# A gated recurrence whose tile outputs and norm stand between its levels

## The chip, the cores and the metric

One core of a Trainium2 chip. The metric is the device time of one execution in microseconds; of the kernel before it is the median of three executions.

## The reference

Two decoder layers for a prompt of 1024 tokens and 64 sample tokens (8 sequences of 8). In each layer one input projection feeds three groups of heads: a short gated convolution, a gated linear recurrence (HGRN2), and sparse attention with a top-k selection; behind them an output projection, cross attention and an MLP. The change is in the recurrence, four heads with a 64 × 64 state each:

```python
sig = jax.nn.sigmoid(g_f)
f = lb_l + (1.0 - lb_l) * sig
kk = (1.0 - lb_l) * (1.0 - sig)
b = jnp.cumsum(log(f))                       # within a chunk
inter = (q * exp(b)) @ S
att[t, s] = sum_k q[t, k] * exp(b[t, k] - b[s, k]) * kk[s, k]     # s <= t
o = inter + att @ v
S_new = exp(bC) * S + (kk * exp(bC - b)).T @ v
o = o * rsqrt(mean(o ** 2) + LN_EPS) * hg_norm * sigmoid(g_g)
```

## The kernel before, in words

The host loop runs over two layers; each layer is a row of blocks, and `mixer_block` (L731) is the second. All five engines have their own program in it, and semaphores order them; there is no planner.

Tokens lie in columns: nine tiles t of 128 columns (the last has the 64 sample tokens), four heads h = 2c + hh, so that a tensor of shape (128, 2, 1088) holds head (c, hh) in the 64 partitions of hh.

*Projections.* PE computes twelve feature chunks (`feat`, L848) and 27 token tiles (`tok`, L858). Last come two chunks of the forget gate GF, nine tiles of the values GI and two chunks of the output gate GG. ACT copies them out of PSUM in that order (L1043 to L1055). Meanwhile DVE runs the top-k selection (L1247 to L1256), and POOL the rotations and the convolution.

*Preparation.* ACT takes the sigmoid of GF (L1047). POOL zeroes the score tiles (L1175), makes KK and the gate f (L1179 to L1185); ACT takes the logarithm (L1053), DVE the running sum BB within each tile (L1261) and, after the last projection, the differences to the tile's end, KH (L1269). ACT then takes two exponentials of 2176 columns, E0 and KH (L1057, L1059), and DVE multiplies QT = GQ · E0 and KH = KK · KH (L1302, L1303), after level 2 of group 0.

*Levels.* The decays within a tile are handled by halving: seven levels, for halves of m = 64, 32, ..., 1 columns, and level 0 for the diagonal. The tiles are worked in three groups of three (`HG_GROUPS`). For each level POOL computes four differences (`diff`, L1195: two chunks c, two halves), ACT one exponential of all of it (L1066), and POOL four products with KK and GQ (`mult`, L1212); the result lies in one of three buffers GL. PE then computes for each tile four small products, one per head (`heads_att`, L904), into one of two pairs of PSUM banks, and DVE copies the level's positions into the score tile `att` by two masked copies of two heads each (L1292). `att` has four slots, so a group must be output before the next group's level 0.

*Tile outputs.* After a group's eight levels PE does for each of its tiles (`tile_out`, L918): the turn of KH (L924), then for each head the product of values and scores (L936) and at once the product of state and QT into the same place (L940), then four products for the state's update (L958). ACT copies the turned KH (L1075) and the output into YT (L1079); DVE updates the state (L1314). The last tile has eight states per head (L948), and its update (L967) waits for POOL, which spreads V for one head at a time (L1232).

*Norm.* After all nine tiles: square (ACT, L1083), sum over each head by a product with ones (PE, L999), scaling with eps, logarithm and exponential (ACT, L1086, L1090, L1091), six instructions on DVE (L1337 to L1339), the product with the gate (POOL, L1238, L1241), and the last product (DVE, L1341). The next block, `attend_block`, starts when all engines and the output DMAs are through.

## Time and profile before

| | us |
|---|---|
| median of three executions | 4632.27 |
| lowest, highest | 4630.41, 4634.08 |
| the profiled execution | 4633.46 |
| its span | 4631.7 |

Busy shares of the span are PE 86%, DVE 44%, POOL 26%, ACT 23%; the mean granted clock of PE is 0.881 of 2.4 GHz. The profile is one execution; its stages can be cut out by time. A row of a timeline has the start and the length of one or several like instructions, the engine, the line, what is written and read, and in brackets how long the engine was idle before and for whom. In rows of PE each fp32 product stands as two records.

### The profile page before, as it was taken

What the parts mean: (1) busy time and instruction counts of PE and PEld (TensorE: products, weight loads), DVE (VectorE), ACT (ScalarE), POOL (GpSimd) and SP (SyncE); (2) the same over time, 40 slices, a digit from 0 to 9 for tenths busy, and PEclk for the clock granted to TensorE, in tenths of its full rate; (3) what the DMA queues carried; (4) which work ended last, traced back from release to release, by engine and by line L of the source; (5) the groups of instructions that cost most, each with busy time, mean ns of one, the idle gap of its engine ahead of it and who ended that gap; (6) DMA issues with size and microseconds to landing.
All of it is one profiled execution on the core that took longest, in us unless ns stands there. A gap on an engine that the chain in (4) does not pass through costs nothing. (4 is left out here: it accounts for less than half of the span.)

```text
span 4631.7 us, 50440 instructions
## 1 busy us (share of the span) xinstructions
PE 3964.4 (86%) x19150; PEld 2720.5 (59%) x19150; DVE 2021.8 (44%) x4111; ACT 1085.5 (23%) x1948; POOL 1215.4 (26%) x1115
## 2 busy tenths in 40 slices
PE   6899886869786999999579998777798879999994
PEld 4344553424455888898444455443344558988883
DVE  5799225412133333333667983263131333333335
ACT  3201224412132112121331112253121321211212
POOL 2016642222123121121220275413030222112112
PEclk8899857879897999999779997588798879999997
DMA  4011002370202111111021100024502021111100
GB/s 139 31 42 39 5 1 78 110 242 5 82 19 73 37 36 54 36 41 41 0 88 37 53 12 5 6 74 165 192 0 82 19 73 37 54 36 36 54 27 38
DMA packets 143022, 254.97 MB, mean 55 GB/s; under 512 B 24577, under 2 KB 76162, under 8 KB 142594
## 3 DMA queue, kind: packets, MB, share of 16 engines
q1 hardware_dynamic: 130562, 215.00, 13.7%
q0 software_dynamic: 12288, 37.76, 2.4%
q8 instruction: 98, 1.61, 0.2%
q14 instruction: 74, 0.61, 0.0%
HBM read 231.31 MB, written 21.42 MB: 55 GB/s over the span
## 5 line engine op out<-in xcount | busy, mean ns | idle before, releaser
L2217 PE MATMUL ps<-ffn_parts 128*128 128x384 f32 (+1 forms) x4608 | 776.2, 329 | 38.5 <-POOL ffn_parts L2296 38.5
L2227 PE MATMUL ps<-ffn_parts 128*128 128x512 f32 (+1 forms) x3456 | 798.6, 391 | 0.0
L2217 PEld LDWEIGHTS ps<-ffn_parts 128*128 128x128 f32 x4608 | 772.5, 188 | 43.2 <-POOL ffn_parts L2296 38.9
L2227 PEld LDWEIGHTS ps<-ffn_parts 128*128 128x128 f32 (+1 forms) x3456 | 624.2, 182 | 163.2 <-DVE arena L2348 12.0
L2348 DVE TENSOR_TENSOR arena<-arena,ps 128x1024 f32<-128x1024 f32 (+1 forms) x288 | 351.3, 1220 | 364.3 <-PE ps L2227 359.9
L853 PE MATMUL ps<-arena,arena_rest 128*128 128x512 f32 (+1 forms) x1152 | 379.5, 492 | 3.7 <-PEq L445 2.7
L863 PE MATMUL ps<-arena_rest,arena 128*128 128x512 f32 (+3 forms) x864 | 318.7, 526 | 2.3 <-ACT arena_rest L1015 2.3
L2301 POOL TENSOR_TENSOR ffn_parts<-arena,ffn_parts 128x1024 fp32r<-128x1024 f32 x64 | 153.5, 2399 | 589.3 <-ACT ffn_parts L2261 589.3
L853 PEld LDWEIGHTS ps<-arena,arena_rest 128*128 128x128 f32 x1152 | 191.8, 193 | 193.5 <-issue 192.2
L322 DVE TENSOR_SCALAR_CACHE_REDUCE arena_rest<-arena_rest,small 128x384 bf16<-128x384 f32 (+4 forms) x330 | 278.8, 875 | 2.1
L1749 POOL TENSOR_TENSOR arena<-arena,arena_rest 128x1024 f32<-128x1024 f32 (+1 forms) x36 | 84.4, 2344 | 647.5 <-DVE arena L1741 647.5
L1828 PE MATMUL ps<-arena_rest,arena 128*128 128x512 f32 (+1 forms) x576 | 249.8, 593 | 1.7 <-issue 1.7
L2340 DVE TENSOR_TENSOR arena<-arena 128x384 f32<-128x384 f32 (+1 forms) x96 | 74.0, 796 | 386.8 <-ACT arena L2280 386.8
L863 PEld LDWEIGHTS ps<-arena_rest,arena 128*128 128x128 f32 (+1 forms) x864 | 157.7, 185 | 142.3 <-issue 130.9
L1410 POOL DMA_INDIRECT arena_rest<-in_kv,kv_rows x128 | 129.9, 1015 | 362.1 <-ACT arena L1569 256.3
L2261 ACT CAST ffn_parts<-arena 128x1024 fp32r<-128x1024 f32 x64 | 67.1, 1049 | 631.9 <-PE ps L2227 618.4
L1828 PEld LDWEIGHTS ps<-arena_rest,arena 128*128 128x128 f32 (+1 forms) x576 | 104.9, 184 | 136.6 <-issue 136.6
L2296 POOL TENSOR_TENSOR ffn_parts<-ffn_raw,ffn_parts 128x512 fp32r<-128x512 f32 x64 | 96.7, 1522 | 309.4 <-ACT ffn_parts L2258 309.4
L318 DVE TENSOR_SCALAR_CACHE_REDUCE arena_rest<-arena_rest,small 128x1088 bf16<-128x1088 f32 (+1 forms) x132 | 168.0, 1310 | 2.3
L2296 POOL TENSOR_TENSOR ffn_parts<-arena,ffn_parts 128x512 fp32r<-128x512 f32 x64 | 82.2, 1295 | 307.8 <-ACT ffn_parts L2258 307.8
L2340 DVE TENSOR_TENSOR ffn_raw<-ffn_raw 128x384 f32<-128x384 f32 (+1 forms) x96 | 48.4, 532 | 242.0 <-ACT ffn_raw L2280 242.0
L1943 PE MATMUL ps<-arena,arena_rest 128*128 128x512 f32 (+1 forms) x384 | 129.0, 499 | 18.9 <-DMA arena_rest<-in_w_xq 18.9
(288 smaller groups left out, 5298.3 us busy)
## 6 DMA issues: line engine op xcount, KB each, us to landing
arena<-in_w_down SPq DMA_DIRECT2D x32, 1024.0 KB, 7.7
arena_rest<-in_kv SPq DMA_DIRECT2D x96, 256.0 KB, 5.5
arena_rest<-in_w_in SPq DMA_DIRECT2D x10, 2048.0 KB, 8.2
ffn_raw<-in_w_up SPq DMA_DIRECT2D x16, 1024.0 KB, 5.9
arena<-in_w_up SPq DMA_DIRECT2D x16, 1024.0 KB, 6.0
out_y_prompt<-arena SPq DMA_DIRECT2D x3, 4096.0 KB, 15.0
arena<-in_kv SPq DMA_DIRECT2D x32, 256.0 KB, 4.4
arena<-out_y_prompt SPq DMA_DIRECT2D x2, 4096.0 KB, 30.2
```

Of the source, the lines that this page charges most:

```text
L318: ch.mark(dve.tensor_scalar(M16[:, moff:moff + w], S[:, off:off + w], thr[:, i:i + 1], None, op, ALU.add, accum_out=cnt[:, i:i + 1]))
L322: ch.mark(dve.tensor_scalar(M16[:, moff:moff + w], S[:, off:off + w], thr[:, i:i + 1], None, op, ALU.add, accum_out=cnt[:, i:i + 1]))
L853: ins = pe.matmul(ps[:, (f % 2) * 1536 + a:(f % 2) * 1536 + b], buf[:, k, c * P:(c + 1) * P], XT[:, k, a:b], start=(k == 0), stop=(k == KC ...
L863: ins = pe.matmul(bank(6 + u % 2, w)[0:R, :], XT[:, k, tcol(t)], buf[:, k, c0:c0 + w], start=(k == 0), stop=(k == KC - 1))
L1410: pool.indirect_dma_start(KV[b % 3][1][:, pg, :], None, i["kv"].rearrange("n p w -> (n p) w"), bass.IndirectOffsetOnAxis(ap=e["kvrow"][:, ...
L1828: ins = pe.matmul(bank(2 * (t % 2) + a)[0:R, :], YT[:, k, tcol(t)], WO[:, k, 512 * a:512 * a + 512], start=(k == 0), stop=(k == KC - 1))
L1943: ins = pe.matmul(ps[:, (c % 2) * 1536 + a:(c % 2) * 1536 + b], WQ[:, k, c * P:(c + 1) * P], HT[:, k, a:b], start=(k == 0), stop=(k == KC ...
L2217: ins = pe.matmul(bank(3 * c + b, y - x), w[:, k, :], h[:, k, x:y], start=(k == 0 and h is HH and w is WH), stop=(k == KC - 1 and w is WL))
L2227: ins = pe.matmul(bank(b0 + a)[0:R, :], u[:, c, tcol(t)], d[:, c, 512 * a:512 * a + 512], start=(c == 0 and u is UH and d is DH), stop=(c ...
L2296: pool.tensor_tensor(WL[:, ks, :], WU[n][:, ks, c * P:(c + 1) * P], WH[:, ks, :], ALU.subtract).then_inc(s_uh, 1)
L2301: pool.tensor_tensor(DL[:, c, :], WD[:, c, :], DH[:, c, :], ALU.subtract).then_inc(s_dl, 1)
L2348: dve.tensor_tensor(X[0:R, t, :], X[0:R, t, :], ps[0:R, b0:b0 + 1024], ALU.add).then_inc(s_ad, 1)
```

## The change

- GF is turned into KK and f by DVE behind the top-k selection instead of by POOL. BB has a place of its own, and the buffers of levels and the mean squares lie where GF was, so that the running sum, the differences to the tile's end, the differences of levels 1 and 2, and level 1 as a whole no longer wait for the last projection.
- The differences of a level are split: DVE does chunk 0, POOL chunk 1. All three buffers are a ring over all 21 levels, and each engine works ahead of PE by one or two levels.
- The score tiles get seven slots instead of four. The four products of a tile lie 256 columns apart, and one masked copy takes all four heads.
- The work is laid out by *slots* k, one for each level of each group (24), and six more. A table `work` puts the tile's jobs between the levels: *turn*, *out*, *norm* (mean square) one slot after another, and *unit* two to four slots behind *turn*. Tiles 0 to 2 begin at slots 9, 11, 13, tiles 3 to 5 at 17, 19, 21, and tiles 6 to 8 at 24, 25, 26.
- In the output the value products of both halves stand side by side, then the two state products.
- ACT squares and copies each tile's output, and takes logarithm and exponential per tile; a table set with both is loaded by hand after the logarithm and after the sigmoid of GG, which stands at slot 7. POOL scales GG at slot 8 and spreads V for four heads at once. DVE scales the mean square and does four instructions per tile.

```diff
-    BB = at("W", 0, 2, TOK)
+    BB = at("S", 2 * TOK, 2, TOK)
+    KH = at("W", 0, 2, TOK)
     QT = at("W", 2 * TOK, 2, TOK)
-    KH = at("W", 4 * TOK, 2, TOK)
-    S0 = at("W", 6 * TOK, DB, 2, HD)
-    VB = at("W", 6 * TOK + 1024, DB, HD)
+    S0 = at("W", 4 * TOK, DB, 2, HD)
+    VB = at("S", 2 * TOK, 4, DB, HD)
...
-    GL = [at("A", 6 * TOK, 2, 384), at("S", 2 * TOK, 2, 384), at("A", 6 * TOK + 768, 2, 384)]
+    GL = [at("C", 0, 2, 384), at("S", 4 * TOK, 2, 384), at("C", 768, 2, 384)]
+    VT = [at("C", 1536, 2, P), at("C", 1792, 2, P)]
...
-    att = at("U", 0, 4, 512)
-    slot = lambda t: t % 3 if t < NT - 1 else 3
-    KHT = at("S", 2 * TOK + 768, 2, 256)
+    KHT = at("W", 7552, 2, 256)
...
+    def att(t):
+        k = t % 6 if t < NT - 1 else 6
+        return at("U", 512 * k, 512) if k < 4 else at("W", 6016 + 512 * (k - 4), 512)
...
+    def diff(eng, ch, L, c):
+        g, n = (L - 1) // 7, (L - 1) % 7 + 1
+        m = LEVELS[n - 1]
+        if L > 3:
+            eng.wait_ge(s_ap, products_until((L - 4) // 7, (L - 4) % 7 + 1))
+        out, b = level_view(L, GL[L % 3], 0)[c], level_view(L, BB, HG_GROUPS[g][0] * P)[c]
+        nb = b.shape[1]
+        ref = b[:, :, 0, m - 1:m].broadcast_to([P, nb, m])
+        ch.mark(eng.tensor_tensor(out[:, :, 0, :], ref, b[:, :, 0, :], ALU.subtract))
+        ch.mark(eng.tensor_tensor(out[:, :, 1, :], b[:, :, 1, :], ref, ALU.subtract))
+        ch.wait()
+        eng.engine_nop().then_inc(s_D[c], 1)
+
+    slots = [(g, n) for g in range(3) for n in range(8)]
+    work = {k: [] for k in range(len(slots) + 6)}
+    for g, (ta, tb) in enumerate(HG_GROUPS):
+        first, stride = (8 * g + 9, 2) if g < 2 else (8 * g + 8, 1)
+        for k, t in enumerate(range(ta, tb)):
+            for job, d in (("turn", 0), ("out", 1), ("norm", 2), ("unit", 3 if g == 2 else 4)):
+                work[first + stride * k + d].append((job, t))
+    todo = lambda k, *kinds: [t for job in kinds for what, t in work[k] if what == job]
+    nlev = lambda k: 7 * slots[k][0] + slots[k][1] if k < len(slots) and slots[k][1] else None
...
-                    part = slice(64 * hh, 64 * hh + 64)
-                    ins = pe.matmul(second(bank(2 * (na % 2) + hh)[0:R, c * P:c * P + R], m), lhs[part, c, cols],
+                    part, a = slice(64 * hh, 64 * hh + 64), 1024 * (na % 2) + 512 * hh + 256 * c
+                    ins = pe.matmul(second(ps[0:R, a:a + R], m), lhs[part, c, cols],
                                     second(rhs[part, c, cols], m), start=True, stop=True)
...
+            def turn_k(t):
                 R = rows(t)
-                if t >= 1:
+                if t == 0:
+                    pe.wait_ge(s_qs, 1)
+                else:
                     pe.wait_ge(s_ke, t)
+                if squared:
+                    pe.wait_ge(s_nv, squared)
                 for c in range(2):
                     ins = pe.transpose(bank(4)[0:R, c * P:(c + 1) * P], KH[:, c, tcol(t)], ident)
                 ins.then_inc(s_kp, 1)
...
+            def tile_out(t):
+
+                R = rows(t)
+                pe.wait_ge(s_ad, products_until(t // 3, 7))
+                if t == 0:
+                    pe.wait_ge(s_hin, 16)
+                else:
                     pe.wait_ge(s_sv, t)
                     pe.wait_ge(s_oe, t)
+
+                def values(c, hh):
+                    h, part = 2 * c + hh, slice(64 * hh, 64 * hh + 64)
+                    return pe.matmul(bank(5 + hh)[part, c * P:c * P + R], GI[0:R, t, h * HD:(h + 1) * HD],
+                                     att(t)[0:R, hh * 256 + c * P:hh * 256 + c * P + R],
+                                     start=True, stop=False, skip_group_check=True)
+
...
+                    if t < NT - 1:
+                        for hh in range(2):
+                            values(c, hh)
...
+                            ins = pe.matmul(bank(5 + hh)[part, c * P:c * P + R], st(t)[part, c, :],
+                                            QT[part, c, tcol(t)], start=False, stop=True, skip_group_check=True)
+                        continue
...
+                    pe.wait_ge(s_vb, 4)
...
+                    ins.then_inc(s_pp, 1)
...
+            def mean_square(t):
+                R = rows(t)
+                pe.wait_ge(s_n1, t + 1)
+                pe.wait_ge(s_ke, turned)
+                if t:
+                    pe.wait_ge(s_nv, t)
+                pe.matmul(bank(4)[:, 256:512].rearrange("p (c s) -> p c s", c=2)[:, :, 0:R], e["cs"]("heads"),
+                          QT[:, :, tcol(t)], start=True, stop=True).then_inc(s_n2, 1)
+
+            turned = squared = 0
+            pe.wait_ge(s_kk, 1)
+            for k in range(len(work)):
+                if k < len(slots):
+                    g, n = slots[k]
...
+                if k == len(slots):
+                    pe.wait_ge(s_ad, na)
+                for t in todo(k, "turn"):
+                    turn_k(t)
+                    turned = t + 1
+                for t in todo(k, "out"):
                     tile_out(t)
...
+                for t in todo(k, "norm"):
+                    mean_square(t)
+                    squared = t + 1
...
+            act.preload_act_table_set("natural_log_exp_and_others")
...
+                act.wait_ge(s_D[0], L)
+                act.wait_ge(s_D[1], L)
+                act.activation(x, x, ACT.Exp).then_inc(s_E, 1)
+
             feat()
+            level(1)
             feat()
-            act.wait_ge(s_b, 1)
...
+            act.activation(KH, KH, ACT.Exp).then_inc(s_kx, 1)
+            act.wait_ge(s_fp, 12)
+            act.activation(E0, BB, ACT.Exp).then_inc(s_e0, 1)
...
+            def o_copied(t):
+                R = rows(t)
+                act.wait_ge(s_op, t + 1)
+                for hh in range(2):
+                    part = slice(64 * hh, 64 * hh + 64)
+                    src = bank(5 + hh, 256)[part].rearrange("p (c s) -> p c s", c=2)[:, :, 0:R]
+                    ins = act.activation(QT[part, :, tcol(t)], src, ACT.Square)
+                    if hh:
+                        ins.then_inc(s_n1, 1)
+                    ins = act.copy(YT[part, 2:4, tcol(t)], src)
+                ins.then_inc(s_oe, 1)
+
+            def root(t):
+                x = KH[:, :, tcol(t)]
+                act.wait_ge(s_nv, t + 1)
+                act.activation(x, VT[t % 2][:, :, 0:rows(t)], ACT.Ln).then_inc(s_nl, 1)
+                act.wait_ge(s_nl, t + 1)
+                act.activation(x, x, ACT.Exp, scale=-0.5).then_inc(s_n3, 1)
+
+            for k in range(len(work)):
+                if k + 1 < len(slots) and slots[k + 1][1] and k:
+                    level(nlev(k + 1))
+                for t in todo(k, "turn"):
+                    k_turned(t)
+                for t in todo(k, "out"):
+                    o_copied(t)
+                for t in todo(k, "norm"):
+                    root(t)
+                if k == 7:
...
+            diff(pool, ch, 1, 1)
+            diff(pool, ch, 2, 1)
+            mult(1)
+            pool.wait_ge(s_fp, 12)
+            pool.wait_ge(s_up, 3 * NT)
+            pool.memset(at("W", 6016, 1536), 0.0).then_inc(s_hz, 1)
+            for k in range(len(work)):
+                L = nlev(k)
+                if L and L + 2 <= 21:
+                    diff(pool, ch, L + 2, 1)
+                if L and L + 1 <= 21:
+                    mult(L + 1)
+                if k == len(slots) - 1:
+                    pool.wait_ge(s_D[0], 21)
+                    pool.wait_ge(s_D[1], 21)
+                    for h in range(4):
+                        pool.tensor_tensor(VB[0:NS, h],
+                                           GI[0:NS, NT - 1, h * HD:(h + 1) * HD].unsqueeze(1).broadcast_to([NS, DB, HD]),
+                                           e["cs"]("batch")[0:NS].unsqueeze(2).broadcast_to([NS, DB, HD]), ALU.mult
+                                           ).then_inc(s_vb, 1)
+                if k == 8:
+                    pool.wait_ge(s_sg, 2)
                     for c in range(2):
...
+                        ch.mark(pool.tensor_scalar(GG[:, c, :], GG[:, c, :], hgn[:, c:c + 1], None, ALU.mult))
                     ch.wait()
...
+                for t in todo(k, "norm"):
+                    x = YT[:, 2:4, tcol(t)]
+                    pool.wait_ge(s_oe, t + 1)
+                    pool.tensor_tensor(x, x, GG[:, :, tcol(t)], ALU.mult).then_inc(s_n4, 1)
...
+            dve.wait_ge(s_sg, 1)
+            ch(dve.tensor_scalar(KK, GF, -1.0, 1.0, ALU.mult, ALU.add))
+            for c in range(2):
+                ch.mark(dve.tensor_scalar(KK[:, c, :], KK[:, c, :], e["oml"][:, c:c + 1], None, ALU.mult))
+                ch.mark(dve.tensor_scalar(GF[:, c, :], GF[:, c, :], e["oml"][:, c:c + 1], e["lb"][:, c:c + 1],
+                                          ALU.mult, ALU.add))
+            ch.wait()
+            dve.engine_nop().then_inc(s_kk, 1)
+
             dve.wait_ge(s_lf, 1)
-            dve.wait_ge(s_up, 3 * NT)
             for c in range(2):
                 ins = dve.tensor_tensor_scan(BB[:, c, :], e["start16"], GF[:, c, :], 0.0, ALU.mult, ALU.add)
-            ins.then_inc(s_b, 1)
-
-            dve.wait_ge(s_b, 1)
-            dve.wait_ge(s_fp, 12)
+                ch.mark(ins)
+            ch.wait()
+            dve.engine_nop().then_inc(s_b, 1)
+            diff(dve, ch, 1, 0)
+            diff(dve, ch, 2, 0)
+
...
+            def keep_att(t, n):
+                nonlocal na
+                R, m = rows(t), LEVELS[n - 1] if n else 0
+                dve.wait_ge(s_ap, na + 1)
+                if n == 0:
+                    if t == 0:
+                        dve.wait_ge(s_hz, 1)
+                    if t == 4:
+                        dve.wait_ge(s_hz, 2)
+                    if 6 <= t < NT - 1:
+                        dve.wait_ge(s_op, t - 5)
+                src = ps[0:R, 1024 * (na % 2):1024 * (na % 2) + 1024].rearrange("p (i s) -> p i s", i=4)[:, :, 0:R]
+                out = att(t)[0:R].rearrange("p (i s) -> p i s", i=4)[:, :, 0:R]
+                q = lvl(n)[0:R, 0:R].unsqueeze(1).broadcast_to([R, 4, R])
+                dve.copy_predicated(second(out, m), second(q, m), second(src, m)).then_inc(s_ad, 1)
+                na += 1
...
+            def unit(t):
+                x, r, v = QT[:, :, tcol(t)], KH[:, :, tcol(t)], VT[t % 2][:, :, 0:rows(t)]
+                dve.wait_ge(s_n3, t + 1)
+                dve.wait_ge(s_nv, t + 1)
+                ch(dve.tensor_tensor(x, r, v, ALU.mult))
+                ch(dve.scalar_tensor_tensor(x, x, -0.5, r, ALU.mult, ALU.mult))
+                ch(dve.scalar_tensor_tensor(x, x, 1.5, r, ALU.add, ALU.mult))
+                dve.wait_ge(s_n4, t + 1)
+                y = YT[:, 2:4, tcol(t)]
+                ch.mark(dve.tensor_tensor(y, y, x, ALU.mult))
+
+            for k in range(len(work)):
+                L = nlev(k)
+                if L and L + 2 <= 21:
...
+                            keep_att(t, n)
+                if k == 1:
+                    dve.wait_ge(s_kx, 1)
+                    ch(dve.tensor_tensor(KH, KK, KH, ALU.mult))
+                if k == 2:
+                    dve.wait_ge(s_e0, 1)
+                    ch(dve.tensor_tensor(QT, GQ, E0, ALU.mult))
+                    dve.engine_nop().then_inc(s_qs, 1)
+                if k == 3:
+                    dve.wait_ge(s_cv, 1)
+                    ch.mark(dve.tensor_copy(YT[:, 0:2, :], CB))
+                for t in todo(k, "out"):
+                    state(t)
+                for t in todo(k, "norm"):
+                    dve.wait_ge(s_n2, t + 1)
+                    dve.tensor_scalar(VT[t % 2][:, :, 0:rows(t)],
+                                      bank(4)[:, 256:512].rearrange("p (c s) -> p c s", c=2)[:, :, 0:rows(t)],
+                                      1.0 / HD, EPS, ALU.mult, ALU.add).then_inc(s_nv, 1)
+                for t in todo(k, "unit"):
+                    unit(t)
```

## Rows read from the trace of the kernel before

**Rows 1.** Stages of the recurrence, both layers: us, busy of each engine, clock, DMA.

```profile
530.30:571.90 41.60, 22.79 (x192) 20.74 (x192) 23.39 (x55) 10.86 (x10) 36.95 (x59) 0.55 0.06 14
571.90:590.50 18.60, 18.53 (x78) 9.27 (x78) 0.96 (x5) 3.03 (x9) 0.00 (x0) 0.50 0.00 0
530.30:727.30 197.00, 134.89 (x847) 93.75 (x847) 64.99 (x170) 45.14 (x60) 102.44 (x171) 0.53 0.03 6
2824.30:3022.90 198.60, 136.47 (x848) 94.46 (x848) 65.07 (x170) 45.16 (x60) 102.49 (x171) 0.52 0.03 6
```

**Rows 2.** Timeline, levels: start us, us, engine, line, operation [idle before, releaser].

```profile
546.32 2.75 DVE L1302 TENSOR_TENSOR arena_rest<-arena_rest,arena 128x2176 f32<-128x2176 f32 x1
...
546.75 2.77 POOL L1216 TENSOR_TENSOR arena<-arena,arena_rest 128x192 f32<-128x192 f32 x1
...
591.73 0.59 POOL L1215 TENSOR_TENSOR arena<-arena,arena_rest 128x192 f32<-128x192 f32 x1 [19.96 <-ACT arena L1066]
...
598.46 2.83 PE L913 MATMUL ps<-arena 64*128 64x64 f32 x24 [1.54 <-POOLq L1218]
...
607.36 0.51 POOL L1207 TENSOR_TENSOR arena_rest<-arena_rest 128x192 f32<-128x192 f32 x1
...
609.36 0.59 POOL L1215 TENSOR_TENSOR arena<-arena,arena_rest 128x192 f32<-128x192 f32 x1
```

**Rows 3.** Timeline of PE: first products and a tile output.

```profile
530.31 1.16 PE L913 MATMUL ps<-arena_rest 64*128 64x128 f32 x16 [1.16 <-ACT arena_rest L1015]
...
571.97 0.69 PE L924 MATMUL ps<-cst,arena_rest 128*128 128x128 f32 x2 [0.83 <-DVE arena_rest L1292]
572.59 0.69 PE L936 MATMUL ps<-arena_rest 128*64 128x128 f32 x2
...
577.53 0.69 PE L958 MATMUL ps<-arena_rest 128*64 128x64 f32 x8
```

**Rows 4.** Timeline around the start of group 0, DVE and ACT.

```profile
511.36 4.74 DVE L1261 TENSOR_TENSOR_SCAN arena_rest<-cst,arena_rest 128x1088 f32<-128x1088 bf16 x2 [46.13 <-ACT arena_rest L1053]
...
533.24 1.29 DVE L1275 COPY arena<-arena_rest 128x2176 f32<-128x2176 f32 x1
...
536.13 0.83 ACT L1066 ACTIVATE arena<-arena 128x768 f32<-128x768 f32 x1
```

**Rows 5.** Timeline, small operations of ACT and DVE, and one of 1088 elements.

```profile
572.70 0.37 ACT L1075 COPY arena_rest<-ps 128x256 f32<-128x256 f32 x1 [9.37 <-PE ps L924]
...
578.27 0.47 DVE L1314 SCALAR_TENSOR_TENSOR arena_rest<-arena_rest,arena,ps 128x64 f32<-128x64 f32 x2 [6.36 <-PE ps L958]
...
593.93 0.77 DVE L1292 COPY_PREDICATED arena_rest<-msk,ps 128x256 f32<-128x256 uint8 x2 [0.47 <-PE ps L913]
...
716.37 1.29 DVE L1337 TENSOR_TENSOR arena_rest<-arena_rest,arena 128x1088 f32<-128x1088 f32 x1 [14.58 <-ACT arena_rest L1091]
```

**Rows 6.** Stages with the level products (L913) alone: groups 1 and 2.

```profile
590.50:623.10 32.60, 23.44 (x192) 21.47 (x192) 0.50 0.00 1
641.70:669.00 27.30, 18.38 (x160) 16.36 (x160) 0.50 0.00 1
```

**Rows 7.** Timeline from the last tile output to the attention.

```profile
682.08 0.48 PE L936 MATMUL ps<-arena_rest 64*64 64x64 f32 x4
...
689.02 1.96 PE L967 MATMUL ps<-arena_rest 64*64 64x512 f32 x2
...
698.36 6.04 POOL L1238 TENSOR_SCALAR arena_rest<-arena_rest,par 128x1088 f32<-128x1088 f32 x2
...
709.70 1.28 ACT L1090 ACT_TABLE_LOAD   x1
...
727.29 1.01 PE L1424 MATMUL ps<-arena 64*128 64x128 f32 x6 [19.87 <-PEq L795]
```

**Rows 8.** DMA issues: KB each, us to landing.

```profile
out_hgrn_sample<-arena_rest SPq DMA_DIRECT2D x2, 512.0 KB, 3.9
```

**Rows 9.** A stage of the attention behind it, all engines, as rows 1.

```profile
748.00:750.00 2.00, 1.96 (x14) 1.11 (x12) 1.52 (x7) 0.86 (x2) 0.99 (x1) 0.70 1.02 377
```

More of the change, by code:

```diff
@@ L953, in tile_out @@
+                    if c == 0:
+                        ins.then_inc(s_oa, 1)
                 ins.then_inc(s_op, 1)
@@ L976, in _ @@
                         pe.wait_ge(s_G, 7 * g + n)
-                    else:
-                        pe.wait_ge(s_kk, 1)
-                        if g == 0:
-                            pe.wait_ge(s_hz, 1)
                     for t in range(ta, tb):
@@ new lines, in _, with k_turned @@
+            act.wait_ge(s_fp, 12)
+            act.activation(E0, BB, ACT.Exp).then_inc(s_e0, 1)
+            def k_turned(t):
+                R = rows(t)
+                act.wait_ge(s_kp, t + 1)
+                if t >= 2:
+                    act.wait_ge(s_pp, t - 1)
+                act.copy(KHT[0:R, t % 2, :], bank(4, 256)[0:R, :]).then_inc(s_ke, 1)
+            def o_copied(t):
+                R = rows(t)
+                act.wait_ge(s_op, t + 1)
+                for hh in range(2):
+                    part = slice(64 * hh, 64 * hh + 64)
+                    src = bank(5 + hh, 256)[part].rearrange("p (c s) -> p c s", c=2)[:, :, 0:R]
[4 more added lines that the diff above has]
+                ins.then_inc(s_oe, 1)
@@ L1082, in _ @@
[L1082 to L1091 removed]
+                    act.preload_act_table_set("natural_log_exp_and_others")
```

268 lines of the change are left out of this document (74 added, 194 removed).

## The prediction

> **What bounds the kernel now.** I read the stages of the span first. In layer 0 PE begins the recurrence at 530.3 us and the sparse attention at 727.3; between them lies the part that the change rewrites, 197.0 us in layer 0 and 198.6 us in layer 1 [rows 1]. I work out layer 0 and double it. In the first of three stretches of level products POOL is busy 37.0 us of 41.6 and PE 22.8; in the stretch of tile outputs behind it PE is busy all the time and POOL does nothing [rows 1], and the other two pairs are like it. Thus the bound changes hands: POOL, PE, POOL, PE, and behind the last output (38 us, [rows 7]) a chain over all engines.
>
> The timeline of POOL and PE shows why. A level costs POOL four differences at a pitch of 0.47 and four products at 0.55 to 0.64, 4.3 us in all, and PE starts the level when POOL has finished it, works 2.84 us and waits 1.5 [rows 2]. While tile outputs run, POOL waits 20 us for ACT, whose next exponential stands behind the tile copies [rows 2]. A tile output is ten groups on PE at a pitch of 0.62 us: turn, value, state, value, state and so on, update [rows 3]. The granted clock is 0.50 there, the lower level of 1.2 GHz; it fell soon after the projections, where PE waited, and does not rise even in the stretch where PE shows 18.5 us busy of 18.6 [rows 1].
>
> **Preparation.** The gate factors leave POOL for DVE, which has been idle for 46 us when its scan begins at 511.4 [rows 4]; the logarithm still stands behind ACT's copies of GI, so the scan moves forward by some us only. PE is busy with projections until 529.2 (its first product at 530.31 less the wait of 1.16 [rows 3]), so this gains nothing by itself. What counts is that the end differences and level 1 are finished before 529.2, and the table load (1.28) with them. Before, ACT ended its work up to level 2's exponential at 537.0 [rows 4]; without the table load and level 1's it ends it at about 535.
>
> **Group 0, slots 0 to 7.** PE does slots 0 and 1 at once and then follows POOL. DVE's KH product (2.8, as its twin QT [rows 2]) starts when level 1 is masked, about 535.0, and ends at 537.8. A POOL instruction that met it took 2.77 us instead of 0.59 [rows 2], so I let POOL stand still until then, and for the QT product (2.75) and the copy of YT (1.29 [rows 4]) too. The Trainium skill has this as a rule ( "SBUF — State Buffer", the section on its two separate sides: a DVE instruction with two SBUF inputs blocks a GpSimd instruction that reads SBUF); it speaks against giving DVE differences, and the trace agrees with the 2.77 us. POOL now does half of the differences: 1.0 + 2.2 per level. The other half on DVE is two instructions of 0.37 (between 0.24 for 64 elements and 1.29 for 1088 [rows 5]); they hold POOL for nothing to 0.75 per level, and I take the middle. So level 7 is ready at 537.8 + 2.2 + 2.75 + 1.3 + 5 × 3.2 + 0.8 (two slower levels) + 5 × 0.38 = 562.7, and PE has done it at 565.8; before, at 571.1 (the turn at 571.97 less the wait ahead of it [rows 3]). Saved: 5.3.
>
> **Slots 8 to 23: PE becomes the bound.** The products of group 1 keep PE busy for 23.4 us, those of group 2 for 18.4 [rows 6]. Their waits on POOL (1.5 each) disappear, since POOL needs 3.2 to 4.0 per level and PE over 5 as soon as a tile's work is in every slot. One wait stays: POOL's two GG products (6.0 us [rows 7]) now stand at slot 8, and level 9 is ready 2.5 us late.
>
> Tiles 0 to 5 are output inside these slots. The change puts two value products side by side, then two state products. Before, one product of 128 columns took a group of 0.62; but the update, four products of 64 columns in the two halves of the array, takes the same 0.62 [rows 3]: two halves run together. So a pair costs 0.62, and the output and update cost 5 × 0.62 = 3.1 instead of 5.6. Without that overlap each pair costs 1.24, 2.5 us more per tile: that is the other end. I go by the update's row. A group of 128 columns takes 0.62, one of 512 columns 1.96 [rows 7]; that leaves 0.17 that no column explains. The Trainium skill ("TensorEngine Tiling (Array Packing)", Key Properties) says that changing the tiling mode drains TensorE; if that were all, only the 0.17 of four fewer changes would go, 0.7 per tile instead of 2.5.
>
> To each tile come the turn 0.62, the mean square over 256 columns 1.05 (twice the 0.45 of 128 columns, and 0.17), and a wait of 0.8 before it: PE must see KHT copied, turn to copy start 0.73 and copy 0.37 [rows 3, 5], less what PE does meanwhile. Six tiles: 6 × 5.57 = 33.4. After a mean square DVE does its scaling (0.4), four unit instructions (0.45 each, same estimate) and two differences (0.75) before it masks the next product, and PE has only two banks: 1.7 us in three slots, with less in others, 6.0 in all. The mask copies themselves (two of 128 elements become one of 256, 0.39 [rows 5]) gain nothing, as PE needs 0.86 per product. Sum: 41.8 + 2.5 + 33.4 + 6.0 = 83.7, to 649.5.
>
> In each slot ACT's exponential for the next level stands behind o_copied (2 squares and 2 copies, 4 × 0.37): from a tile's last product 1.5 + 0.84 + 2.2 + handoffs 0.3 = 4.8 us to the next level on PE's table, against 5.7 that PE needs meanwhile (update 0.6 and the turn slot 5.1 to 5.3). It is hidden, by 0.9 only.
>
> **The tail.** Mask wait 0.8, turns 6 to 8 1.9, waits 1.3, outputs 6 and 7 6.2, mean square 1.05, output 8 7.0 as before (682.1 to 689.0), four updates 3.9 (two halves at once; 7.9 if not [rows 7]): 22.2. The spread of V is ready by then (4 us of POOL at slot 23), so POOL's turns between the updates are gone. Then DVE: state 1.3, scaling 0.4, units of tiles 6, 7 and 8 1.8 + 1.8 + 1.3: 6.7 with no table load. The output DMA of the state is issued after 1.3 and lands 3.9 later [rows 8], 5.7 with handoffs: just under it, where before it was hidden by far. With some 0.5 to the next block, the part ends at 649.5 + 29.4 = 678.9. Before, from the end of output 8 (689.0) to 727.3 were 38 us [rows 7]; now 11.
>
> **Sum.** 727.3 − 678.9 = 48.4 per layer, 96.8 in two. The profiled execution took 4633.46 (span 4631.7), so 4536.7; the median is 1.2 lower: **4536**. What cannot be told from no change is 0.2%, 9.3 us.
>
> **Bounds of what isn't in the trace.** The preloaded table set: if Ln and Exp still load one after another as they do now (1.28 each [rows 7]), ACT gets 2.56 per tile; in the slots that uses up the 0.9 of cover and costs 1.7, in all 15 per layer; lower end zero, which I take, because the load is stated once. Overlap of pairs: 0 (taken) to 8 × 2.5 = 20 per layer. Port: 0 to 4. The merged mask copy over two banks: 0.39 to 0.50, both under PE's 0.86.
>
> **Rivals.**
> 1. *The clock rises.* PE works nearly without a gap from slot 8 on. For: the clock rose between 748 and 750 in a stretch of attention in which PE was as busy as that [rows 9]. Against: 18.6 us of drained groups did not raise it [rows 1]. At 2.4 GHz two tiles of slot 0 took 1.16 us [rows 3], at 1.2 GHz three tiles with half the columns took 2.83 [rows 2]. A pair of slots then costs about 9 instead of 12, as the ACT and POOL chain of 4.8 comes to stand free: 7 × 3 = 21 more per layer, 4494.
> 2. *The saving is smaller.* Pairs do not overlap (4536 + 2 × 20 = 4576), or tables are loaded and the port holds (4536 + 2 × 19 = 4574). For: each pair writes to two banks, the update to one. Against: the row of the update.
> 3. *Slower.* The exponential behind o_copied is not covered. The 20 us wait of POOL for ACT [rows 2] is this queue order, now present at each of nine tiles instead of at two group ends. If level and tile work become one serial chain, a tile costs its own 12 and 4.8 more in both of its slots, 9.6: 86 per layer against the saved 48, so 4536 + 172 = 4708. It decides from 48 / 9 = 5.3 us per tile on. Against: exponentials are issued one slot ahead.
> 4. *Nothing changes*, because what sets the end of the block is a DMA or the next block's start: attention's first product waited for the block's boundary, not for one engine [rows 7]. Against: every engine but one is idle there for most of the last 38 us, so a shorter chain must bring the boundary forward.
>
> **How the numbers follow.** Forecast 0.52 (4515 to 4562, from the unknown waits of a handoff, ± 1.5 us per tile and layer), clock 0.19, smaller saving 0.24, slower 0.04, nothing 0.01. The range takes in 4494 and 4576 with a few us of their own: 4486 to 4584, which leaves out about 0.15. Faster 0.95, same 0.01, slower 0.04.
>
> **What would show it.** Right: the scan at about 502 to 507; PE's first gap behind level 1 to about 540; level 7 done near 566; values as four records in 0.6 us; PE over 85% busy from 566 to 650; the attention's first product near 679; granted clock 0.50. Wrong: PE waiting for POOL in the slots with a tile (rival 3), records of values 0.6 apart each (rival 2), ACT_TABLE_LOADs between the levels, or a granted clock of 1.00 in the slots (rival 1). A gain below 60 us would refute the sum even with the right sign.

## The result, and the profile after

| | before | after |
|---|---|---|
| median, us | 4632.54 | 4474.18 |
| lowest, highest | 4630.41, 4634.20 | 4469.15, 4478.78 |
| the profiled execution | 4633.46 | 4476.61 |
| its span | 4631.7 | 4474.8 |

The ratio is 0.9658, 95% interval 0.9647 to 0.9668 (eight executions each). The gain is 158 us where 97 were forecast, and 4474 lies below the low end of the range, 4486.

I read the stages first. The windows view of after has the recurrence in both layers (columns: window, its length, busy time of PE, PE's weight loads, DVE, ACT and POOL, granted clock, DMA share, GB/s):

```profile
531.00:675.80 144.80, 114.18 (x854) 84.73 (x854) 82.30 (x174) 44.73 (x89) 85.66 (x135) 0.53 0.04 9
...
2749.00:2894.60 145.60, 114.17 (x852) 84.70 (x853) 82.73 (x174) 45.77 (x89) 86.42 (x135) 0.53 0.04 9
```

Before it took 197.0 and 198.6 [rows 1]. So some 52 us per layer come from the stage that was changed, where the forecast had 48. That explains about 10 of the 61 us by which the gain exceeds the forecast; most of the surprise must be elsewhere. Cutting both spans at the first products of each later stage finds it in one place, the last stage of cross attention in each layer, from the first turned tile (L1976, now L2059) to the first product of the MLP. First the kernel before, layers 0 and 1:

```profile
1308.00:1479.50 171.50, 118.64 (x491) 79.84 (x488) 59.20 (x97) 58.59 (x104) 46.25 (x18) 0.77 0.13 42
...
3607.80:3780.10 172.30, 119.47 (x490) 80.06 (x489) 59.27 (x97) 58.59 (x104) 46.18 (x18) 0.76 0.13 41
```

The same stage after, layer 0 (3475.8 to 3623.2 in layer 1):

```profile
1257.00:1404.50 147.50, 110.73 (x492) 74.71 (x490) 58.36 (x95) 37.47 (x88) 46.25 (x18) 0.81 0.15 48
```

No line of that stage was touched, yet it is 24.0 and 24.9 us shorter, and ACT has 21 us less to do. What ACT lost is in the groups by line. Before had, for the layer norm's logarithm (L1727) and exponential (L1728), in all 54 tiles of both layers:

```profile
L1727 ACT ACT_TABLE_LOAD x54 | 69.3, 1283 | 1.0
L1728 ACT ACT_TABLE_LOAD x54 | 69.3, 1283 | 0.9
```

After has no such rows. Of ACT's table loads there are left one at the start of the program (L235), two at each of five lines in or around the gates (L1104, L1110, L1111, L1167, L1168), and a new one at the start of each layer:

```profile
L576 ACT ACT_TABLE_LOAD x2 | 2.6, 1283 | 28.9 <-issue 17.8 <-PEq L238 11.0
```

The set loaded by hand in the recurrence was still in place when the layer norms came, and served them too. Why that reaches the end in this stage shows in the timeline before, at one tile:

```profile
1392.22 0.60 PE L1976 MATMUL ps<-cst,arena 128*128 128x128 f32 x4
...
1393.02 1.28 ACT L1727 ACT_TABLE_LOAD   x1
...
1394.32 0.20 ACT L1727 ACTIVATE small<-small 128x1 f32<-128x1 f32 x1
1394.54 1.28 ACT L1728 ACT_TABLE_LOAD   x1
...
1395.94 0.57 ACT L2058 COPY arena<-ps 128x512 f32<-128x512 f32 x1
...
1396.56 0.65 PE L1976 MATMUL ps<-cst,arena 128*128 128x128 f32 x4 [3.74 <-ACT arena L2058]
```

PE turns the first half of a tile and can go on only when ACT has copied it (L2058), and the copy is queued behind two loads. After, the same wait is 1.05 us:

```profile
1324.74 0.66 PE L2059 MATMUL ps<-cst,arena 128*128 128x128 f32 x4 [1.05 <-ACT arena L2141]
```

The balance: recurrence 52.2 + 54.1 = 106.3 (from the last L853 or L889 product to the attention's first), cross attention's last stage 24.1 + 24.9 = 49.0, all else 1.6. In that rest, layer 1's stretch from the attention's first product to the first turned tile went from 584.9 to 581.2, while layer 0's was 580.7 before and 581.3 after. In a_alt below, with the table loads back, the two are 582.3 and 581.4, so I take this for scatter rather than a part of the change.

### The profile page after: what moved, and what is told of

Read it like the earlier page. It is cut to its first block and busy times, and to the rows that moved or that the text cites. A ratio compares the mean times of both kernels' runs of the same rounds, so it can differ in the third digit from the quotient of the medians.

```text
span 4474.8 us, 50506 instructions
## 1 busy us (share of the span) xinstructions
PE 3903.4 (87%) x19162; PEld 2692.3 (60%) x19162; DVE 2077.0 (46%) x4145; ACT 951.3 (21%) x1902; POOL 1169.8 (26%) x1039
## 5 line engine op out<-in xcount | busy, mean ns | idle before, releaser
L889 PE MATMUL ps<-arena,arena_rest 128*128 128x512 f32 (+1 forms) x1152 | 379.4, 492 | 3.7 <-PEq L445 2.7
L889 PEld LDWEIGHTS ps<-arena,arena_rest 128*128 128x128 f32 x1152 | 191.7, 193 | 193.4 <-issue 192.1
L318 DVE TENSOR_SCALAR_CACHE_REDUCE arena_rest<-arena_rest,small 128x1088 bf16<-128x1088 f32 (+1 forms) x132 | 168.0, 1310 | 2.3
L949 PE MATMUL ps<-arena_rest 64*128 64x64 f32 (+2 forms) x1088 | 127.6, 406 | 45.4 <-POOLq L1263 23.9
```

The costliest lines, as they stand in the source:

```text
L318: ch.mark(dve.tensor_scalar(M16[:, moff:moff + w], S[:, off:off + w], thr[:, i:i + 1], None, op, ALU.add, accum_out=cnt[:, i:i + 1]))
L889: ins = pe.matmul(ps[:, (f % 2) * 1536 + a:(f % 2) * 1536 + b], buf[:, k, c * P:(c + 1) * P], XT[:, k, a:b], start=(k == 0), stop=(k == KC ...
L949: ins = pe.matmul(second(ps[0:R, a:a + R], m), lhs[part, c, cols], second(rhs[part, c, cols], m), start=True, stop=True)
```

## Experiments

**A** is the stage of the recurrence, from the start of the last L853 (L889) product to the start of the attention's first, **B** cross attention's last stage as above; layers 0 and 1. Medians in us; the kernel before gave 4630.5 to 4633.4 beside them.

| run | median | A | B |
|---|---|---|---|
| before | 4632.5 | 198.4, 200.0 | 171.5, 172.3 |
| after | 4474.2 | 146.2, 145.9 | 147.4, 147.4 |
| b_set | 4578.1 | 197.1, 198.6 | 147.4, 147.4 |
| b_swap | 4606.9 | 199.8, 199.9 | 155.8, 156.5 |
| a_alt | 4526.8 | 146.2, 146.0 | 174.0, 171.7 |
| a_auto | 4530.5 | 149.6, 149.6 | 171.9, 171.7 |
| a_turns | 4515.6 | 165.7, 165.5 | 147.3, 147.6 |
| a_end | 4516.5 | 168.0, 168.2 | 147.4, 145.7 |
| a_pool | 4487.7 | 152.7, 152.7 | 147.7, 147.7 |
| a_two | 4473.8 | 146.2, 146.3 | 147.4, 147.4 |
| a_gg | 4473.7 | 145.1, 144.9 | 147.5, 147.4 |
| a_tile | 4467.7 | 142.2, 142.1 | 147.4, 145.7 |
| a_both | 4460.8 | 139.8, 139.8 | 147.4, 147.4 |

### The table set alone (b_set)

```diff
+            act.preload_act_table_set("natural_log_exp_and_others")
             ch(act.activation(KH, E0, ACT.Ln))
```

> The kernel before with one line: the table set that has logarithm and exponential is loaded by hand ahead of the norm's logarithm at the end of the recurrence. Theory (tables): the automatic loads go from all 54 layer-norm tiles, not only from the recurrence. The cross attention's last stage was 24.0 and 24.9 us shorter in the changed kernel, and the recurrence saves one of two loads of 1.28 per layer: 4632.5 - 48.9 - 2.6 = 4581, with up to 3.3 more from stretches ahead of that stage (4577 to 4585). Stage of the cross attention's turns 147 instead of 171.5 us, no table loads in the layer norms. Rival (the recurrence's new order or clock leaves the later stage shorter): 4632.5 - 2.6 = 4630, the stage stays at 171.5.

Measured 4578.1 (ratio 0.9882, 0.9866 to 0.9899), theory 4581. Both stages B fall to 147.4, A falls by 1.3 and 1.4, one load each. One line in the old kernel gives a third of the whole gain. The layer norms of the output projection and of the MLP lose as many loads, and their stages keep their length within the scatter: there the loads were covered. From the MLP's first product to the next layer's last L853 product it is 1343.4 before and 1344.1 in b_set; the stretch with the output projection's norm, from the attention to the first turned tile, goes from 580.7 and 584.9 to 581.7 and 579.6.

### The recurrence alone (a_alt)

```diff
                     act.preload_act_table_set("natural_log_exp_and_others")
+            act.preload_act_table_set("exp_and_others")
             keep(e, ch, "act")
```

> The changed kernel with one line: at the end of the recurrence the set with the exponential alone is loaded, so that the layer norms alternate between two tables as before. Theory (tables): the gain of the recurrence alone is left, 4474.2 + 48.9 + 0 to 3.3, and up to 1.3 per layer for the load itself: 4526 (4522 to 4530), near the 4536 that was predicted from the recurrence; 108 loads in the layer norms. Rival (the later stages gained by something else): 4474 to 4477.

Measured 4526.8 (0.9771, 0.9755 to 0.9788), theory 4526. The 108 loads are back, B is back at 174.0 and 171.7, and A is that of after. The two parts add up: a_alt lies 105.4 below before and b_set 54.1; less the 2.7 in A, which both have, that is 156.8 of 158.4.

### Where the loads stand in ACT's queue (b_swap)

```diff
-                if 2 <= t < NT + 2:
-                    ln.act(act, ch, t - 2)
                 if t >= 3:
                     hcopy(t - 3)
+                if 2 <= t < NT + 2:
+                    ln.act(act, ch, t - 2)
```

> The kernel before, tables as they were (108 loads in the layer norms), with one thing turned round on ACT in the cross attention's tile loop: the copy of the turned tile stands ahead of the layer norm's logarithm and exponential instead of behind them. It tells how the loads reach the end. Theory (PE waits 99 us in 36 rows for that copy, which stands behind two loads; the loads themselves are then covered by scores and row maximum of the next tile): most of the 48.9 us comes back without touching a table, 4632.3 - 35 to 49 = 4590, stage 171.5 down to 147 to 154. Rival (ACT's work per tile is the bound there, wherever the loads stand): 4632, stage 171.

Measured 4606.9 (0.9951, 0.9933 to 0.9968): 24 us faster by the medians, 29 by the spans of the profiled executions, and above the 4590 that the theory gave. The theory started from a wrong number: its 99 us of waits in 36 rows count each wait twice, as one of PE and one of PE's weight loads. PE itself waits 47 us in 18 rows, 23.5 of them in layer 0. The waits of PE ahead of L1976 in layer 0 tell what was right and what was missed; before, then b_swap:

```profile
L1976 PE MATMUL ps<-cst,arena x72: 272/311/477, 1308.0 to 1459.9; 128*128 128x128 f32 x64, 64*128 64x64 f32 x8
its engine sat idle before it (us, times) until:
  ACT arena L2058: 23.5, 9
  POOL arena L1750: 10.1, 2
```

```profile
L1976 PE MATMUL ps<-cst,arena x72: 272/273/477, 1309.4 to 1445.7; 128*128 128x128 f32 x64, 64*128 64x64 f32 x8
its engine sat idle before it (us, times) until:
  POOL arena L1750: 21.2, 3
  ACT arena L2058: 6.1, 9
```

The wait for the copy goes (23.5 to 6.1), with all 108 loads still there, so it is their place ahead of the copy that cost the time. But the swap opens another wait: a tile's logarithm now stands behind the copies of the tile before it, which PE must turn first. In the timeline before, the loads of tile 7's norm run ahead of the copy of tile 6; in b_swap they run behind it, and PE then waits for POOL, the norm's last engine. First before, then b_swap:

```profile
1434.92 1.28 ACT L1727 ACT_TABLE_LOAD   x1
...
1444.12 0.58 ACT L2058 COPY arena<-ps 128x512 f32<-128x512 f32 x1 [6.18 <-PE ps L1976]
```

```profile
1421.29 0.59 ACT L2058 COPY arena<-ps 128x512 f32<-128x512 f32 x1 [0.75 <-PE ps L1976]
1421.89 1.28 ACT L1727 ACT_TABLE_LOAD   x1
...
1431.27 1.12 PE L1976 MATMUL ps<-cst,arena 128*128 128x128 f32 x4 [10.02 <-POOL arena L1750]
```

Before, PE's waits for POOL at tiles 7 and 8 are 7.30 and 2.77; in b_swap they are 10.02 and 9.98, and tile 6 has one of 1.22: 11.1 more. And PE's busy time in B falls from 118.6 to 109.2 us for the same products. Sum: −17.4 + 11.1 − 9.4 = −15.7, which is what B shows (171.5 to 155.8).

That last term is the clock. In b_set too, PE waits 15.8 less for the copy (7.7 of 23.5) and is busy 8.0 less (118.6 to 110.7), 23.8 of the 24.1. Behind a short wait eight products of L1954 take 1.89 us; before, behind the long wait, eight of them took 2.83. First b_set, then the kernel before:

```profile
1323.48 1.89 PE L1955 MATMUL ps<-arena_rest 128*128 128x256 f32 x8
```

```profile
1330.07 1.11 PE L1976 MATMUL ps<-cst,arena 128*128 128x128 f32 x4 [3.74 <-ACT arena L2058]
...
1330.98 2.83 PE L1954 MATMUL ps<-arena_rest 128*128 128x256 f32 x8
```

The windows view of PE alone has the granted clock (columns: window, its length, PE busy, granted clock, DMA share, GB/s), before ahead of that wait, behind it, and later:

```profile
1322.00:1326.00 4.00, 4.00 (x24) 1.00 0.00 0
1330.00:1332.50 2.50, 2.43 (x8) 0.50 0.00 0
1333.00:1343.00 10.00, 10.00 (x43) 1.00 0.00 0
```

In b_set the clock is 1.00 from 1308 to 1345. Over the whole stage it rises from 0.77 to 0.81. So the clock falls to its lower level, 1.2 GHz, where PE has stood for the 3.74 us, and does not where it stands for 1.05. The two kernels differ in one line, and that line takes both away, the waits and the slow products.

### Loads inside the recurrence (a_auto)

```diff
-            act.preload_act_table_set("natural_log_exp_and_others")
...
-                    act.preload_act_table_set("natural_log_exp_and_others")
```

> The changed kernel with both loads by hand taken out, so that every logarithm and exponential gets its own load. It tells what the loads cost inside the recurrence, against the run in which only the layer norms alternate. Theory: ACT is busy 45 of 145 us there, so the two loads per tile (2.57 us) are hidden between the levels and stand on the path only for the last one or two tiles: 2.6 to 5.2 per layer, 4526 + 5 to 10 = 4533. Rival 1 (the prediction's upper bound, cover of 0.9 us used up in each slot): 15 per layer, 4556. Rival 2 (all nine tiles exposed): 23 per layer, 4572.

Every per-tile logarithm and exponential now loads its table (18 + 18 loads more), and A is 3.4 and 3.6 longer than in a_alt: the theory's 2.6 to 5.2 per layer, not 15 and not 23. The median is 3.7 above a_alt (the intervals overlap); A is the sharper reading. In the slots the loads lie beside PE's work. ACT, in a slot with a norm:

```profile
592.99 0.37 ACT L1134 COPY arena_rest<-ps 128x256 f32<-128x256 f32 x1 [2.09 <-PE ps L963]
593.38 1.28 ACT L1151 ACT_TABLE_LOAD   x1
595.15 0.42 ACT L1151 ACTIVATE arena_rest<-arena_rest 128x256 f32<-128x256 f32 x1 [0.48 <-DVE arena_rest L1417]
595.58 1.28 ACT L1153 ACT_TABLE_LOAD   x1
596.88 0.42 ACT L1153 ACTIVATE arena_rest<-arena_rest 128x256 f32<-128x256 f32 x1
```

### Pairs of halves (a_turns)

```diff
                         for hh in range(2):
                             values(c, hh)
-                        for hh in range(2):
                             part = slice(64 * hh, 64 * hh + 64)
```

> The changed kernel with value and state products alternating per half of the array, as before. Theory (two products in the two halves run together only when they stand side by side): four more groups of 0.62 us per tile, 8 tiles and 2 layers, 40 us less what the waits of PE take up: 4474 + 30 to 40 = 4509. Rival 1 (only changes of the tiling mode count, 0.17 each, 0.7 per tile): 4485. Rival 2 (PE has slack there): 4474.

Measured 4515.6 (0.9747, 0.9731 to 0.9763), theory 4509; A grows by 19.5 and 19.6, against 8 tiles × 2.5 = 20. The timeline of after has four records in a group, that of a_turns two, and a group takes 0.62 either way:

```profile
588.90 0.69 PE L978 MATMUL ps<-arena_rest 128*64 128x128 f32 x4
589.52 0.69 PE L988 MATMUL ps<-arena_rest 64*64 64x128 f32 x4
590.14 0.69 PE L978 MATMUL ps<-arena_rest 128*64 128x128 f32 x4
590.77 0.69 PE L988 MATMUL ps<-arena_rest 64*64 64x128 f32 x4
```

```profile
593.93 0.69 PE L978 MATMUL ps<-arena_rest 128*64 128x128 f32 x2
594.55 0.69 PE L987 MATMUL ps<-arena_rest 64*64 64x128 f32 x2
```

Two products of the same form in the two halves of the array run together if they follow each other directly, though they write to two banks. Following directly in two halves is not enough: in a_turns the state product of one half (64*64) comes straight before the value product of the other (128*64), and each still takes its own 0.62. A change of mode alone (0.7 per tile) would have given 4485.

### Outputs at the end of their group (a_end)

```diff
-                work[first + stride * k + d].append((job, t))
+                work[8 * g + 7 if g < 2 and d < 2 else first + stride * k + d].append((job, t))
```

> The changed kernel with turns and outputs of tiles 0 to 2 and 3 to 5 together behind the last level of their group instead of between the levels of the next one; the norms stay between the levels. Theory: PE loses what it did while POOL prepared the next level: in the levels POOL needs 3.2 to 4.0 per level against PE's 2.84, some 0.8 x 7 = 6 us per group, and the chain state, output, state costs some 1.5 us for each tile in a row: 2 groups x 10 = 20 us per layer, 4474 + 40 = 4514 (4500 to 4530). Rival (the ring of level buffers alone covers POOL, place of outputs does not matter): 4474 to 4480.

Measured 4516.5 (0.9748, 0.9733 to 0.9763), theory 4514; A grows by 22. PE waits for ACT between the outputs, and then twice for POOL:

```profile
571.65 0.69 PE L978 MATMUL ps<-arena_rest 128*64 128x128 f32 x4 [1.80 <-ACT arena L1146]
...
587.51 2.82 PE L949 MATMUL ps<-arena_rest 64*128 64x64 f32 x24 [5.52 <-POOLq L1263]
...
597.09 2.83 PE L949 MATMUL ps<-arena_rest 64*128 64x64 f32 x24 [6.76 <-POOLq L1263]
```

The wait of 5.52 ends when POOL has multiplied level 1 of group 1, whose exponential is queued on ACT behind the copies of the outputs and behind the sigmoid of the gate GG with its two table loads, 4.6 us in all. The wait of 6.76 is for POOL's own two products on GG:

```profile
580.90 2.02 ACT L1167 ACTIVATE arena_rest<-arena_rest 128x2176 f32<-128x2176 f32 x1
```

```profile
587.51 6.06 POOL L1289 TENSOR_SCALAR arena_rest<-arena_rest,par 128x1088 f32<-128x1088 f32 x2
```

So the total agrees with the theory, but not term by term: the theory counted POOL's pace and the chain between outputs and had neither of these side jobs, which in after run beside PE's products, but for a wait of 2.76 us (shown below).

### Differences all on POOL (a_pool), masked copies in two (a_two)

```diff
                 if L and L + 2 <= 21:
+                    diff(pool, ch, L + 2, 0)
                     diff(pool, ch, L + 2, 1)
```

> The changed kernel with all four differences of a level on POOL again. Theory: in group 0, where POOL sets the pace, each level costs 1.1 us more, six levels, less 2 us per layer for the shared port that DVE no longer takes; later slots with a tile take PE over 5 us and hide POOL's 4.3: 4474 + 9 = 4483. Rival 1 (the port holds POOL for all of DVE's differences, so the split gains nothing): 4474. Rival 2 (POOL sets the pace in groups 1 and 2 too): 15 levels x 1.1 more per layer, 4507 or above.

Measured 4487.7 (0.9684, 0.9671 to 0.9697), A longer by 6.5 and 6.8 where the theory had 4.5: the split is worth 13 us, more than the 9 expected.

```diff
-                dve.copy_predicated(second(out, m), second(q, m), second(src, m)).then_inc(s_ad, 1)
+                for i in (0, 2):
+                    ins = dve.copy_predicated(second(out[:, i:i + 2], m), second(q[:, i:i + 2], m),
+                                              second(src[:, i:i + 2], m))
+                ins.then_inc(s_ad, 1)
```

> The changed kernel with two masked copies of two heads each instead of one of four. Theory (as predicted, no effect): two copies of 0.39 or less still lie under PE's 0.86 us per product: 4474 to 4477. Rival: DVE is late in the slots with a norm (PE waits 9.6 us per layer for the copies); then each tile's extra 0.2 to 0.4 us stands on the path in some 15 to 30 of the 72 products, 4 to 8 us per layer: 4482 to 4490.

Measured 4473.8 (0.9654, 0.9641 to 0.9667), A unchanged: four heads per masked copy gain nothing by themselves, as forecast.

### The gate's products, twice, and the pieces (a_gg, a_tile, a_both)

```diff
-                if k == 8:
-                    pool.wait_ge(s_sg, 2)
...
+                if k == 12:
+                    dve.wait_ge(s_sg, 2)
```

> The changed kernel with the two products that scale the output gate GG moved from POOL (slot 8) to DVE (slot 12). Theory: PE's waits of 4.69 us at slot 2 stay, the one of 2.76 us behind slot 8 goes: 2.5 per layer, 4474 - 5 = 4469. Rival 1: the wait moves to DVE, whose mask copies are behind the two products (2 x 0.75 us or more, and PE has two banks): 4474 to 4477. Rival 2: level 9 waits for its exponential anyway: 4474.

After has POOL's two products (6.06 us) and then PE's wait:

```profile
565.46 6.06 POOL L1289 TENSOR_SCALAR arena_rest<-arena_rest,par 128x1088 f32<-128x1088 f32 x2
...
575.15 2.83 PE L949 MATMUL ps<-arena_rest 64*128 64x64 f32 x24 [2.76 <-POOLq L1263]
```

In a_gg (4473.7) that wait is gone and A is only 1.1 shorter: rival 1 in spirit, though the wait came back where I had not looked. POOL's first tile product at slot 11 needs the scaled gate, and slot 12 is too late for it; POOL stood still, and PE two slots later:

```profile
586.41 0.73 POOL L1291 TENSOR_TENSOR arena<-arena,arena_rest 128x256 f32<-128x256 f32 x1 [6.07 <-DVEq L1414]
...
590.64 2.83 PE L949 MATMUL ps<-arena_rest 64*128 64x64 f32 x24 [3.18 <-POOLq L1263]
```

a_tile leaves these products on POOL and cuts DVE's two of 2176 elements (KH, QT) into nine pieces of a tile each, in the even slots from 8 on and slot 23, and moves DVE's copy into YT from slot 3 to slot 9:

```diff
-                if k == 1:
-                    ch(dve.tensor_tensor(KH, KK, KH, ALU.mult))
-                if k == 2:
-                    ch(dve.tensor_tensor(QT, GQ, E0, ALU.mult))
+                if k in (8, 10, 12, 14, 16, 18, 20, 22, 23):
+                    ch.mark(dve.tensor_tensor(KH[:, :, v], KK[:, :, v], KH[:, :, v], ALU.mult))
+                    ch.mark(dve.tensor_tensor(QT[:, :, v], GQ[:, :, v], E0[:, :, v], ALU.mult))
```

> The changed kernel with the two DVE products over all tokens (KH and QT, 2.75 us each, slots 1 and 2 of group 0) cut into nine pieces of one tile each in the even slots from 8 on, and the copy into YT moved from slot 3 to slot 9. Theory (DVE's two-input products hold POOL, which sets the pace in group 0): group 0 ends 5.5 + up to 1.3 us earlier per layer, and DVE's 7.6 us more in the later slots cost 0 to 3: 4474 - 2 x 4.5 = 4465. Rival 1 (POOL is not held, the products were free): 4474 to 4478. Rival 2 (the pieces delay masks and the two banks): slower, 4480 or above.

a_both has the same pieces, moves the gate's products to DVE at slot 9, and the copy into YT to slot 14:

```diff
+                if k == 9:
+                    dve.wait_ge(s_sg, 2)
+                    for c in range(2):
+                        ch.mark(dve.tensor_scalar(GG[:, c, :], GG[:, c, :], hgn[:, c:c + 1], None, ALU.mult))
```

> The changed kernel with the KH and QT products cut into pieces of a tile (as in the run before) and the two products on GG moved from POOL to DVE, this time at slot 9, ahead of the first tile product that POOL makes with them (in the earlier run they stood at slot 12, and POOL waited 6 us for them); the copy into YT at slot 14. Theory: the wait of 3.13 us behind slot 8 goes and nothing takes its place: 2 x 2.5 less than with the pieces alone, 4467.7 - 5 = 4463, and DVE's copy and products may give 0 to 2 back. Rival (the wait moves again, to DVE's masks or to the exponential): 4468 or above.

a_tile measured 4467.7 (0.9644, 0.9629 to 0.9659), theory 4465, A 4.0 and 3.8 shorter. The medians' own scatter is of that size, and the interval overlaps that of after; A is the reading. a_both adds the gate's products on DVE at slot 9, ahead of their first reader: 4460.8 (0.9631, 0.9618 to 0.9644), theory 4463, A 6.4 and 6.1 below after. That is 13 us below the changed kernel, with an interval that does not touch its own, and the fastest of all. In after POOL is held while DVE makes the KH product:

```profile
536.20 2.87 POOL L1261 TENSOR_TENSOR arena_rest<-arena_rest 128x192 f32<-128x192 f32 x1
536.21 2.41 DVE L1407 TENSOR_TENSOR arena_rest<-arena_rest 128x2176 f32<-128x2176 f32 x1
...
540.52 2.82 PE L949 MATMUL ps<-arena_rest 64*128 64x64 f32 x24 [4.69 <-POOLq L1263]
```

In a_both PE waits 2.40 at that place:

```profile
537.27 2.82 PE L949 MATMUL ps<-arena_rest 64*128 64x64 f32 x24 [2.40 <-POOLq L1262]
```

From the first product to level 7 it is 25.5 us instead of 30.8 (5.3 saved; the theory had 5.5 and up to 1.3). In a_tile it is 25.6; of these 5.2 us A keeps 4.0, and the rest is lost in the later slots, where DVE now has the pieces. The runs move the copy into YT together with the products, and do not tell its share: in after a POOL difference takes 1.47 us under that copy. So large DVE operations under a stage that POOL paces are not free.

## Why the prediction was wrong

**The step that failed** is "Bounds of what isn't in the trace. The preloaded table set": there the load by hand was priced only inside the recurrence, from 0 to 2.56 us per tile of cost, with no gain possible. The sum had no term at all for what the load does behind the block. The set stays in place behind the block (in b_set one load by hand in each layer's recurrence leaves none in the layer norms), and the trace before did show who would profit: 108 loads of 1.28, 138.6 us of ACT, in groups of their own, a third of which stand ahead of a copy that PE waits for. I had read table loads only between 530 and 727 us. The term missing from the sum measured 49.0 us for two layers (the fall of B, 24.1 and 24.9); between the medians of a_alt and after it is 52.6. The prediction's 4536 stands beside 4526.8 measured for the recurrence without that effect, so for the recurrence itself the sum was 9 us short.

The Trainium skill ("ScalarE: Activation LUTs", "Table sets: the hidden batching unit") says that a logarithm and then an exponential need one load, as one set has both. The rows show two loads per pair where the placement was left to the compiler, in before and in a_auto, and none where the set had been loaded by hand (b_set). If the rule had held without the load, the old kernel would already have stood near b_set's 4578, by my estimate.

**Preparation**: right. The scan starts at 502.5 (502 to 507 forecast), level 1's exponential ends at 516. POOL has finished level 1 at 518.6 and PE takes it at 531.1, so the earlier scan does not set the start of A.

**Group 0**: level 7 starts on PE at 561.9 and ends at 564.7; forecast 565.8. The KH product held POOL 2.87 us (2.8 taken), the QT product 2.55 (2.75), the copy into YT 1.47 (1.3).

**Slots 8 to 23**: the last of them ends at 647.3 (forecast 649.5). The wait behind the gate's products was 2.76 (2.5 forecast). Two waits for POOL of 0.29 and 1.43 stayed in group 2, where the forecast had none. Waits for DVE's masks come to 5.2 of the 6.0, among them one of 2.63. Pairs run together: 2.4 per tile, measured by a_turns. Waits ahead of the mean squares are 0.5, not 0.8. The exponential behind the tile's copies stayed covered, and rival 3 did not come.

**The tail**: 29.4 forecast from the last slot to the attention, 28.5 measured. Output 8 ends at about 665.0, and the four updates take 3.7 (3.9). The attention's first product:

```profile
675.78 1.22 PE L1507 MATMUL ps<-arena 64*128 64x128 f32 x8 [4.43 <-PEq L831]
```

**Doubling layer 0** left out 2 us: A fell by 52.2 in layer 0 and by 54.1 in layer 1.

**Rivals.** The clock did not rise in the recurrence: 0.50 in the slots. It rose elsewhere, in B, by the waits that went. PE is busy 71.12 of 84 us from 566 to 650, 84.7%, just under the "over 85%" of the prediction's list. A smaller saving and no change are both refuted.

## What to carry to other kernels

An instruction that sets a mode of an engine (a table set) must be priced over the whole program, at every later reader: list the groups of that instruction in the entire span, and for each ask what is queued behind it. Of the 108 loads, those of two norms cost nothing that the spans show, and the 36 of the third cost 49 us, because there a copy that PE waits for stood behind them. And where one engine paces a stretch, look at what holds that engine (here DVE's wide operations and POOL's own side jobs) and move it to where another engine is the bound, but ahead of its first reader.

## What the runs showed of the hardware

- A table load takes 1.28 us, and the ACTIVATE starts at once behind it (1393.02 + 1.28, then 1394.32). The Trainium skill ("ScalarE: Activation LUTs", "What ACT_TABLE_LOAD costs") adds a drain of about 1.38 us; by it two loads would cost an estimated 5.3. Here the first load starts 0.02 us behind the copy ahead of it, and the two lengthened PE's wait from 1.05 to 3.74, 2.7 for two.
- PE's waits of 3.7 us were followed by products at the lower clock, granted 0.50 instead of 1.00: eight products of 256 columns took 2.83 instead of 1.89 us. After three of the five such waits in layer 0 the turn itself already took 1.1 instead of 0.66; after the other two (1366.44, 1396.56) it took 0.65, and the clock fell less than two microseconds later. A third of what the loads cost in B was this.
- DVE's masked copy of 256 elements over two banks takes 0.44 us, and 0.73 for 512. In after, POOL's instructions of 192 elements mostly take 0.5 to 0.7, beside DVE's small instructions too, but three of layer 0 took longer: 2.87 and 2.55 under DVE products of 2.41 and 2.42, and 1.47 under a DVE copy of 1.28.
